# Constant multiplications into an unread PSUM bank, a reordered mixer and one transfer for x, in a kernel of two blocks

**Profile.** The page is one execution under the profiler, slowest core; times in us unless marked ns, Lnnn a source line. Parts: engine busy times, 40 slices in busy tenths (PEclk is TensorE's granted clock), DMA queues, the critical chain, the costliest instruction groups (busy, mean ns, idle before and its releaser), DMA issues.

```text
span 3084.8 us, 40562 instructions
## 1 busy us (share of the span) xinstructions
PE 2908.3 (94%) x16366; PEld 2149.8 (70%) x16366; DVE 958.2 (31%) x1409; ACT 937.5 (30%) x1598; POOL 829.0 (27%) x644
## 2 busy tenths in 40 slices
PE   6999889998999999999988989999989899999998
PEld 4887668887888888868767768888744744444443
DVE  2505550123111111160542122222487323232324
ACT  3226442123221122232643233222464211111131
POOL 3323223334222322443313444444410200000011
PEclk9999999999999999999999989999999899999999
DMA  5124321111111221212421222232220469999940
GB/s 206 55 69 165 110 90 62 61 62 48 62 59 57 69 68 51 79 41 79 155 83 63 88 96 82 84 110 88 87 87 28 198 287 402 409 401 409 401 194 27
DMA packets 62183, 406.48 MB, mean 132 GB/s; under 512 B 7232, under 2 KB 8656, under 8 KB 18160
## 3 DMA queue, kind: packets, MB, share of 16 engines
q1 hardware_dynamic: 57600, 393.77, 34.3%
q0 software_dynamic: 1872, 6.72, 0.6%
q10 hardware_dynamic: 2592, 4.30, 0.4%
HBM read 402.66 MB, written 2.10 MB: 131 GB/s over the span
## 4 chain that ended last, share of the span: by engine, by line
PE 79%; issue 8%; DVE 4%; ACT 4%; POOL 3%; DMA 1%; ACTq 0%; POOLq 0%; DVEq 0%
PE ps L585 45%; PE ps L1026 7%; PE ps L1049 4%; PE ps L753 3%; POOL half_slots L1619 3%; PE ps L780 3%; PE ps L734 3%; PE ps L1068 2%; PE ps L1096 2%; PE ps L992 2%; PE ps L621 2%; PE ps L594 1%; PE ps L913 1%; PE ps L610 1%; DVE expert_parts L2338 1%
## 5 line engine op out<-in xcount | busy, mean ns | idle before, releaser
L585 PE MATMUL ps<-h_parts,half_slots 128*128 128x512 f32 (+1 forms) x5952 | 1164.7, 357 | 38.1 <-POOL half_slots L1619 14.5
L585 PEld LDWEIGHTS ps<-h_parts,half_slots 128*128 128x128 f32 x5952 | 983.8, 190 | 219.0 <-issue 31.2
L1619 POOL TENSOR_TENSOR half_slots<-ring,half_slots 128x1024 fp32r<-128x1024 f32 (+3 forms) x280 | 600.1, 2144 | 1083.6 <-ACT half_slots L1164 1083.2
L1164 ACT ACTIVATE half_slots<-ring 128x1024 fp32r<-128x1024 f32 (+3 forms) x280 | 267.5, 956 | 1271.8 <-PE ps L585 1260.7
L585 PE MATMUL ps<-hidden_parts,half_slots 128*128 128x512 f32 (+1 forms) x1584 | 305.1, 355 | 0.0
L585 PEld LDWEIGHTS ps<-hidden_parts,half_slots 128*128 128x128 f32 x1584 | 261.0, 188 | 43.6
L585 PE MATMUL ps<-y_parts,half_slots 128*128 128x512 f32 (+1 forms) x1152 | 229.3, 359 | 9.9 <-DVE y_parts L1940 9.7
L1026 PE MATMUL ps<-second_block,scratch 128*64 128x512 f32 x1024 | 223.3, 594 | 1.4 <-ACT scratch L1549 0.9
L585 PEld LDWEIGHTS ps<-y_parts,half_slots 128*128 128x128 f32 x1152 | 192.9, 191 | 44.3 <-issue 11.8
L1026 PEld LDWEIGHTS ps<-second_block,scratch 128*64 128x64 f32 x1024 | 74.6, 137 | 142.8 <-issue 142.8
L1993 DVE TENSOR_TENSOR first_block<-ps,first_block 128x768 f32<-128x768 f32 (+1 forms) x44 | 36.3, 825 | 434.0 <-PE ps L585 434.0
(11 more groups left out here) (313 smaller groups left out, 2969.9 us busy)
## 6 DMA issues: line engine op xcount, KB each, us to landing
second_block<-experts SPq DMA_DIRECT2D x192, 1024.0 KB, 9.0
ring<-stream SPq DMA_DIRECT2D x146, 1024.0 KB, 4.8
ring<-stream SPq DMA_DIRECT2D x16, 768.0 KB, 4.2
ring<-stream SPq DMA_DIRECT2D x16, 640.0 KB, 3.9
ring<-stream SPq DMA_DIRECT2D x16, 512.0 KB, 3.7
first_block<-bias POOLq DMA_DIRECT2D x16, 384.0 KB, 4.5
second_block<-w_gate SPq DMA_DIRECT2D x4, 1024.0 KB, 7.9
X<-xT ACTq DMA_DIRECT2D x8, 256.0 KB, 9.3
```

The source lines that it names most:

```text
L585: last = nc.tensor.matmul(ps[s % 2][:, a:b], part(x, s)[:, k, :], parts[y][:, tile + k, a:b], start=start and k == 0 and n == 0, stop=stop ...
L1164: act.activation(part(0, s), raw_half(s), ACT.Copy).then_inc(hi_done, 1)
L1619: nc.gpsimd.tensor_tensor(part(1, s), raw_half(s), part(0, s).bitcast(fp32), ALU.subtract)\
```

**Timings so far.**

| | before |
|---|---|
| time, median of 3 | 3089.24 us (3089.12 to 3089.36) |
| profiled execution, own time | 3086.72 us |
| its span | 3084.8 us |
| TensorE matmul busy | 2908.3 us (94%) |
| TensorE weight load busy | 2149.8 us (70%) |
| VectorE / ScalarE / GpSimd busy | 958.2 / 937.5 / 829.0 us |
| mean granted TensorE clock | 0.975 of full speed |

**Reference program.**

```python
def rms_norm(x, g):
    xf = x.astype(jnp.float32)
    y = xf * lax.rsqrt(jnp.mean(xf * xf, axis=-1, keepdims=True) + EPS)
    return (y * g.astype(jnp.float32)).astype(x.dtype)
...
    for l in range(DEPTH):
        mod = silu_c @ w_mod[l] + b_mod[l]
        sh1, sc1, g1, sh2, sc2, g2 = jnp.split(mod[:, None, :], 6, axis=-1)
        h = modulate(rms_norm(x, norm1[l]), sh1, sc1)          # h * (1 + scale) + shift
        na_q, na_k, na_v, gq, gk, gv, ga, gb = jnp.split(h @ w_in[l], IN_SPLITS, axis=-1)
...
def _conformer_conv(v, g, w_dw, b_dw, ln_g, ln_b):
    u = v * jax.nn.sigmoid(g)
    u = _causal_depthwise_conv(u, w_dw, b_dw)
    return jax.nn.silu(_layernorm(u, ln_g, ln_b))

def _rglru(x, w_r, b_r, w_i, b_i, lam):
    r = jax.nn.sigmoid(jnp.einsum('bshi,hij->bshj', xh, w_r).reshape(B, S, C) + b_r)
    i_g = jax.nn.sigmoid(jnp.einsum('bshi,hij->bshj', xh, w_i).reshape(B, S, C) + b_i)
    log_a = -LRU_C * r * jax.nn.softplus(-lam)
    a = jnp.exp(log_a)
    u = jnp.sqrt(-jnp.expm1(2.0 * log_a)) * (i_g * x)
    ...                                                         # h[t] = a[t] * h[t-1] + u[t]
```

**Patch.** A helper `stay_busy` issues products of constants into a PSUM bank that nobody reads; it is called at the beginning and between the steps of `spread_sum`. The eight modulation slots no longer pass through the ring: all go to places of their own in SBUF, queued at once, with x as a single transfer between them. The first norm's squares are summed by VectorE and its `spread_sum` is placed among the modulation products, which alternate between two banks and two row buffers. In the mixer the convolution and the layer norm's mean come ahead of the gates, and the orders of ScalarE and VectorE follow. The rest of the diff (semaphores, counts of filled slots, layout of x on the host) is left out.

```diff
 
...
 
+def fills(n):
+
+    return 16 * ((n - HEAD) // RING + 1)
+
+
...
         h_parts = at("h_parts", 4096, 2 * KD * T, f32r)
+        head_low, head_high = at("mod_head_low", 4096, 6 * SLOT), at("mod_head_high", B0 + 9216, 2 * SLOT)
         B = at("first_block", B0, 26112)
...
 
+        HROW = [mrow[:, :], view(B, 13824, 256)]
+
+        def head_slot(n):
+
+            place, x = (head_low, n) if n < 6 else (head_high, n - 6)
+            return place[:, x * SLOT:(x + 1) * SLOT]
+
         def raw_half(s):
...
             def load(n, i=0):
 
                 m = n - RING
+                if m < HEAD:
+                    m = -1
                 if m >= 0 and SPLIT[2 * m]:
...
 
+            for n in range(HEAD):
+                sp.dma_start(head_slot(n), stream[n]).then_inc(head_in[n // 2], 16)
+                if n == 1:
+                    sp.dma_start(X[:, :, :].rearrange("p k n -> p (k n)"), x_tiles).then_inc(x_loaded, 16)
             for l in range(LAYERS):
                 for name, count in layer_slots(l):
+                    if name == "mod_head":
+                        continue
                     load_phase(SLOT0[l, name], count)
             load_phase(SLOT0[2, "w_in2"], 8)
...
-                pe.wait_ge(loaded[n % RING], 16 * (n // RING + 1) + extra)
+                pe.wait_ge(loaded[n % RING], fills(n) + extra)
 
             def wait_half(s, extra=0):
...
                 kept.append((tile, l))
 
-            def spread_sum(n, nt):
-
+            def stay_busy(count, rows=ident, columns=cst[:, 0:256]):
+
+                for _ in range(count):
+                    nc.tensor.matmul(ps[3][:, 0:256], rows, columns, start=True, stop=True)
+
+            def sum_squares(n, nt):
 
                 pe.wait_ge(summed, 7 * n + 7)
                 for c in range(nt // P):
                     nc.tensor.matmul(ps[2][:, c:c + 1], NGS[n][:, 0, c * P:(c + 1) * P], onesm[:, 0:1], start=c == 0, stop=False)
+                if n:
+                    stay_busy(2)
                 pe.wait_ge(squared, 8 * n + 8)
                 for c in range(nt // P):
                     last = nc.tensor.matmul(ps[2][:, c:c + 1], CGS[n][:, 1, c * P:(c + 1) * P], onesm[:, 0:1], start=False,
                                             stop=c == nt // P - 1)
                 last.then_inc(ms_ready, 1)
 
+            def spread_sum(n, nt):
+
+                if n:
+                    sum_squares(n, nt)
+                    stay_busy(2)
                 pe.wait_ge(rstd_ok, 2 * n + 2)
                 for a, b in pieces(nt):
                     last = nc.tensor.matmul(ps[2][:, a:b], ones1, NGS[n][:, 1, a:b], start=True, stop=True)
                 last.then_inc(spread, 1)
-
+                if n in (1, 2, 3):
+                    stay_busy(5)
+
+            pe.wait_ge(small_ok, 1)
+            stay_busy(11, mrow[:, 0:P], mrow[:, :])
             pe.wait_ge(inputs, 32)
             pe.wait_ge(silu_done, 1)
-            for n in range(8):
-                mod_slot(n, 2 * n, 0, n == 0)
-            mod_turn()
+            def head_rows(n):
+
+                pe.wait_ge(head_in[n // 2], 32)
+                if n >= 2:
+                    pe.wait_ge(mod_kept, n - 1)
+                w = head_slot(n).rearrange("p (k n) -> p k n", n=256)
+                for k in range(KD):
+                    g = 32 * (k % 4)
+                    last = nc.tensor.matmul(ps[n % 2][g:g + 32, 0:256], sc2[:, k, :], w[:, k, :], start=k < 4, stop=k >= 4)
+                last.then_inc(steps, 2)
+
+            def head_turn(n):
+
+                pe.wait_ge(mod_kept, n + 1)
+                for half in range(2):
+                    c = 768 + 2 * (2 * n + half)
+                    last = nc.tensor.matmul(ps[3][:, c:c + 2], HROW[n % 2][:, half * P:(half + 1) * P], fold, start=True,
+                                            stop=True)
+                last.then_inc(mod_turned, 1)
+
+            for n in range(HEAD):
+                head_rows(n)
+                if n:
+                    head_turn(n - 1)
+                if n == 1:
+                    stay_busy(14)
+                if n == 4:
+                    sum_squares(0, T)
+                if n == 6:
+                    spread_sum(0, T)
+            head_turn(HEAD - 1)
+            stay_busy(8)
+            kept += [None] * HEAD
 
             for l in range(LAYERS):
-                spread_sum(2 * l, T)
+                if l:
+                    spread_sum(2 * l, T)
 
...
 
             def conv_mean():
 
-                pe.wait_ge(gact, 8)
-                pe.wait_ge(conv_k, 3)
-                pe.wait_ge(conv_kp, 1)
+                pe.wait_ge(conv_k, 4)
                 for t in range(4):
-                    last = nc.tensor.matmul(ps[2][:, 0:NL], onesm, CV[:, t, :], start=t == 0, stop=t == 3)
+                    last = nc.tensor.matmul(ps[1][:, NL:2 * NL], onesm, CV[:, t, :], start=t == 0, stop=t == 3)
                 last.then_inc(lnm, 1)
 
             def conv_variance():
 
                 for t in range(4):
                     pe.wait_ge(lns, t + 1)
-                    last = nc.tensor.matmul(ps[3][:, 0:NL], onesm, TH[:, t, :], start=t == 0, stop=t == 3)
+                    last = nc.tensor.matmul(ps[0][:, NL:2 * NL], onesm, TH[:, t, :], start=t == 0, stop=t == 3)
                 last.then_inc(lnm, 1)
 
             s0 = 2 * SLOT0[2, "w_in2"]
@@ -938,10 +1005,9 @@
                 else:
                     plain_product(s)
                 if j == 11:
-                    lru_gates()
                     convolve(0)
                     conv_mean()
-                if j == 12:
+                    lru_gates()
                     conv_variance()
 
...
             act.dma_start(cst[:, :], consts).then_inc(inputs, 16)
-            for k in range(KD):
-                act.dma_start(X[:, k, 0:NL], xT[k * P:(k + 1) * P, :]).then_inc(x_loaded, 16)
-                act.dma_start(X[:, k, NL:T], ctxT[k * P:(k + 1) * P, :]).then_inc(x_loaded, 16)
             act.wait_ge(inputs, 32)
-            act.wait_ge(sc_zero, 1)
+            act.wait_ge(small_ok, 2)
             act.activation(sc2[:, :, 0:2], vcol("c2", 0, 16).rearrange("p (k n) -> p k n", n=2), ACT.Silu)\
                .then_inc(silu_done, 1)
 
@@ -1120,7 +1183,7 @@
             def squares(n, nt, tiles=range(KD)):
                 for m in tiles:
                     if n == 0:
-                        act.wait_ge(x_loaded, 32 * (m + 1) if m == KD - 1 else 256)
+                        act.wait_ge(x_loaded, 16)
                     elif n == 6:
                         act.wait_ge(x_upd, 1 + m)
...
 
-            act.wait_ge(small_ok, 1)
+            act.wait_ge(small_ok, 3)
             squares(0, T)
             for l in range(LAYERS):
                 ntq = T if l == 0 else NL
+                root(2 * l, T)
                 if l == 0:
                     upper(2 * SLOT0[0, "gq"])
                     upper(2 * SLOT0[0, "gq"] + 1)
-                root(2 * l, T)
                 upper_h(l, 0, T)
 
...
 
+            for n, t in enumerate(PE_CONV):
+                act.wait_ge(conv_p, TAPS * (n + 1))
+                act.activation(CV[:, t, :], ps[n][:, NL:2 * NL], ACT.Identity, bias=vcol("conv_b", t)).then_inc(conv_k, 1)
+            for t in range(4):
+                act.wait_ge(lnc, t + 1)
+                act.activation(TH[:, t, :], CV[:, t, :], ACT.Square).then_inc(lns, 1)
             for j in range(8):
                 t, g = j // 2, j % 2
                 act.wait_ge(gpe, j + 1)
                 act.activation((LA, LU)[g][:, t, :], ps[2 + (j % 4) // 2][:, 512 * (j % 2):512 * (j % 2) + 512],
                                ACT.Sigmoid, bias=vcol(("b_r", "b_i")[g], t)).then_inc(gact, 1)
+            act.wait_ge(lnm, 2)
+            act.activation(LNR, ps[0][:, NL:2 * NL], ACT.Sqrt, bias=epsc[:, 0:1], scale=2.0).then_inc(lnr, 1)
             act.wait_ge(r_lam, 1)
             for t in range(4):
                 act.wait_ge(gact, 2 * t + 1)
@@ -1484,24 +1555,16 @@
             for t in range(4):
                 act.wait_ge(lth, t + 1)
                 act.activation(LA[:, t, :], LA[:, t, :], ACT.Exp, scale=lam8[:, 7, t:t + 1]).then_inc(lexp, 1)
+            raw(12)
             for t in range(4):
                 act.wait_ge(lm2, t + 1)
                 act.activation(TH[:, t, :], TH[:, t, :], ACT.Sqrt).then_inc(lsq, 1)
-            for n, t in enumerate(PE_CONV):
-                act.wait_ge(conv_p, TAPS * (n + 1))
-                act.activation(CV[:, t, :], ps[n][:, NL:2 * NL], ACT.Identity, bias=vcol("conv_b", t)).then_inc(conv_kp, 1)
-            for t in range(4):
-                act.wait_ge(lnc, t + 1)
-                act.wait_ge(lscan, t + 1)
-                act.activation(TH[:, t, :], CV[:, t, :], ACT.Square).then_inc(lns, 1)
-            raw(12)
-            act.wait_ge(lnm, 2)
-            act.activation(LNR, ps[3][:, 0:NL], ACT.Sqrt, bias=epsc[:, 0:1], scale=2.0).then_inc(lnr, 1)
```

(93 more changed lines are left out.)

**Predicted.** The prediction saw TensorE waiting on a chain through the other engines, with transfers setting the pace at the beginning. Its terms, -7 (beginning), -6 (norms) and -6 (mixer), sum to -19 us, giving 3070 us, range 3061 to 3081.

**After the run.** Change in run time: -0.44%.

The changed kernel takes 3074.99 us (median of 6, 3073.51 to 3076.11) against 3089.18 us (median of 6, 3086.68 to 3089.56): a ratio of 0.9956, with a 95% interval of 0.9943 to 0.9968. The two profiled spans differ by 13.1 us (3084.8 and 3071.7).

The account below looks back on a forecast made before the run.

Parts of the forecast that it names:

- The mixer (-6): Mixer: convolution fills the 8.02 us wait before the gates, gates' passes go 5.94 to 3.5, less a new wait: -6 us.
- The new wait of 3 to 4 us for VectorE: Mixer, ahead of the mean: TensorE would newly wait 3 to 4 us for VectorE's convolution, counted against the gain.
- The beginning (-7): Start to first layer product: last slot lands at 37 to 41 us, product starts near 49.5 instead of 56.54: -7 us.
- The norms (-6): Norms: constants speed up the spread and second sums; -6 us counted of a possible -10.
- a danger that the forecast named: Norms: constants at half pace, 0.87 us each, delay every norm 1 to 1.5 us (+8); slower kernel given 0.05.
- The estimate of 1.6 us for a spread and about 1 us for the second sums: Norms: gain at each of three norms, with the spread's four passes going from 2.93 us to 1.3.

**Why the prediction was right in direction and size, and where it was wrong.**

The forecast was 3070 us, as -7 at the beginning, -6 at the norms and -6 in the mixer; measured were 3074.99, from 3089.18 (a ratio of 0.9956, 0.9943 to 0.9968).

**The main cause is the mixer's new order, not the constants.** With that order alone in the kernel before, the stretch with the mixer fell from 593.2 to 585.8 us, by 7.4, and the kernel's time by 5.6 (2.5 to 8.6); with every constant taken out of the changed kernel the stretch was 585.6 and the kernel still took 3077.4 us (0.9971 of the kernel before). All else together makes up the rest of the 13.1 us between the two spans. The constants' net share is small and not well known: 1.3 us by the spans with and without them (3071.7 and 3073.0), 2.4 by the medians, 4.6 by the ratios.

**The mixer (-6): the mechanism was right, the size a little low, one step wrong.** The wait of 8.02 us before the gates went, since the convolution's taps fill it, and the gates' second eight passes took 3.67 us in place of 5.94. The new wait of 3 to 4 us for VectorE, ahead of the mean, did not come: it was 0.78 us. The forecast had kept VectorE's old start. In the trace VectorE's wait of 3.51 us for a weight half is gone, it began its last tile 3.6 us sooner relative to TensorE, and the tile ended with the taps, at 2322.0 us; 3.6 us later it would have given the wait that was forecast (an estimate from these rows). The order of VectorE changed there, as one convolution tile is split around a weight half; that this split removed the wait is read from the trace and was not tried alone. Some was given back where the output product waits for VectorE's lower parts, 4.67 us in place of 2.29.

**The beginning (-7): this step failed; it gave 1.4 us.** The forecast took the transfers for the bound, let the last slot land at 37 to 41 us and the layer's first product start near 49.5. The last slot landed at about 34, as the transfers, all queued at once, ran at 418 to 424 GB/s, where the estimate had 312 to 343. After it the forecast allowed 5 to 9 us; TensorE needed 15, because from about 25 us on its granted clock was 0.5, the 1.2 GHz level, and it had no wait left from 29.5 us to the last turn at 49.5. The first product came at 55.68. The kernel before showed the sign: of the 30 us from 14 to 44 TensorE was busy 24.05 us, and in the first 75 us its modulation products (L621) waited only 1.6 us for slots and its turns (L610) 4.4 us for VectorE's copies. The waits of TensorE in the kernel before (total us, times, longest):

```profile
PE ps L610 <- DVE mod_rows L1830: 4.4, 8, 0.5
...
PE ps L621 <- DMA ring<-stream: 1.6, 3, 1.2
```

With half of the modulation's products left out the turn came at 44.3 us in place of 49.5 under the same transfers, which shows that TensorE's work was the bound.

The constants did not help here. Without those at the beginning the last wait for a tile of h ended at 67.6 us, with them at 68.1. With enough of them the clock held at 1.0 and the same products took about 10 us in place of 20.0, but the constants then took about 7 us of the same engine, and the turn came at 49.3 us. The Trainium skill, in "TensorE: Matmul & The Clock Gate", section "What's actually happening", calls the lower clock the default, which activity releases. The traces agree that it can be released: a modulation slot took 1.07 us at 1.0 and 1.93 at 0.5. But from 32 to 52 us of the changed kernel TensorE was busy in every window and the clock stayed at 0.5.

**The norms (-6): the term was too large, and a danger that the forecast named, constants at half the pace that hold up a norm, came true once.** In place of -6 all constants together gave 1 to 5 us, as said above. The estimate of 1.6 us for a spread and about 1 us for the second sums was about right at the second norm: the spread took 1.56 us in place of 2.93, the second sums 1.50 in place of 2.47, and the stretch became 2.4 us shorter (573.0 to 570.6). The forecast counted three such norms, but only the second and the third of those with constants have a spread of four passes; from the fourth on it is two. At the third norm the spread still took 2.80 us with the same constants around it, and the stretch gained nothing (536.35 to 536.22). The fourth gave about 1 us (its spread took 1.12 us in place of 2.08). At the last norm the constants ran at half the pace, 0.51 us for a pass, and held up the sums: 6.54 us from the first sum to the spread, against 4.37 in the changed kernel without constants, a loss of 2.2 (3.81 in the kernel before, whose sums ran at the full pace). The kernel before showed a sign of that danger: at its last norm TensorE had stood 2.55 us, and the two passes of the spread took 2.07 us, half the pace of the mixer's taps. A kernel with constants at the second to the sixth norm alone, none at the beginning and none at the last norm, took 3072.15 us (0.9948, 0.9932 to 0.9965).

The direction was right by the mixer. The size came within 5 us of the forecast (14.2 us gained in place of 19) partly by luck, as the mixer gave more than its term (8.7 in place of 6) while the two others gave less.

What stays open: why the clock held at the second norm's spread (1.56 us) and fell ahead of the third's (2.80), with the same waits ahead of both in the kernel before (0.88 and 1.6 us). No run here shows it.

**What to carry to other kernels.**

Fill a wait with work that is needed anyway before you fill it with constants: the convolution moved into an 8 us wait gave 7.4 us in its stretch, all constants together 1 to 5. Weigh constants against the wait that they go into and by the pace that they will have there: at the second norm they ran at the full pace (1.11 us for two of them) and the norm became 2 us shorter; at the last norm they ran at half of it (2.05 us) and delayed the step behind by 2.2; at the beginning, on an engine almost without idle time, they cost about what they gave. After a change that unties transfers, sum again the work of the engine behind them, at the pace that its rows show.

**What the runs showed of the hardware that was not expected.**

TensorE was busy in every microsecond from 32 to 52 us of the changed kernel, and its granted clock stayed at 0.5 all that time.

In the kernel before, the windows of the beginning give the granted clock as 1.00, while a modulation slot took 1.93 us, the time that it takes at 0.50 in the changed kernel (1.07 at 1.00). There the record of the clock was misleading, and the durations tell the pace.

The load rate depended on the queue: 274 to 297 GB/s between 28 and 44 us with a ring of two slots, and 418 to 424 GB/s with all slots queued. The DMA engines' busy share was 0.85 to 0.94 in the first stretch, so a rate divided by that share (the 343 GB/s of the forecast) understated what the engines could carry. The Trainium skill, in "DMA: Bandwidth & Descriptors", section "Where 436 GB/s comes from", gives 435 GB/s as the ceiling of the SBUF ports and says that for loads from HBM a limit of about 358 binds. The 418 to 424 GB/s measured from 24 to 36 us stay under the first and exceed the second, so that limit did not bind here, with one core running.
